# First expert of a mixture-of-experts stage: its tokens in halves, its first weight residuals on another engine, and the stores and shares around the gathers in another order

**Profiler page.** How to read it: one execution, slowest core, us unless ns; L and a number is a source line. 1 busy time by engine, 2 the same in 40 slices (tenths; PEclk the granted TensorE clock), 3 DMA queues, 4 the chain that set the end, 5 groups by cost and what they waited for, 6 DMA issues and landing times.

```text
span 1015.0 us, 15189 instructions
## 1 busy us (share of the span) xinstructions
PE 952.6 (94%) x5102; PEld 788.0 (78%) x5102; DVE 830.8 (82%) x1213; ACT 649.1 (64%) x910; POOL 256.3 (25%) x337
## 2 busy tenths in 40 slices
PE   4999989999999999999969999898999999999992
PEld 3898868677888888888749988687888888888881
DVE  7977657679989989899884686488999898998995
ACT  4345631067888888888744456215888888888871
POOL 1433333441111111110323233335311111111021
PEclk8999989979999999999979999999999999999996
DMA  9854831389999999999983134419999999999873
GB/s 353 275 153 137 262 132 63 132 314 385 366 366 367 362 359 370 365 369 342 239 281 132 41 128 137 169 52 347 381 379 374 377 363 358 377 373 352 312 212 108
DMA packets 118318, 278.28 MB, mean 274 GB/s; under 512 B 8771, under 2 KB 11067, under 8 KB 118238
## 3 DMA queue, kind: packets, MB, share of 16 engines
q1 hardware_dynamic: 99648, 240.40, 65.8%
q0 software_dynamic: 11040, 21.14, 7.4%
q10 hardware_dynamic: 7566, 15.96, 4.5%
HBM read 266.51 MB, written 30.37 MB: 293 GB/s over the span
## 4 chain that ended last, share of the span: by engine, by line
PE 82%; DVE 9%; DMA 3%; issue 2%; ACT 2%; POOL 2%; DVEq 0%; SPq 0%; ACTq 0%; POOLq 0%
PE PS L1000 23%; PE PS L673 12%; PE PS L1005 11%; PE PS L1044 11%; PE PS L1048 6%; PE PS L985 3%; PE PS L850 2%; PE PS L851 2%; PE PS L852 2%; PE PS L1024 1%; DMA xs<-H 1%; DVE H L1635 1%; PE PS L764 1%; DVE w_lo L1288 1%; POOL D4lo L2350 1%
## 5 line engine op out<-in xcount | busy, mean ns | idle before, releaser
L1501 DVE TENSOR_TENSOR w_lo<-ring,w_hi 128x1024 fp32r<-128x1024 f32 x256 | 303.1, 1233 | 42.4 <-ACT w_hi L2035 38.8
L2035 ACT ACTIVATE w_hi<-ring 128x1024 fp32r<-128x1024 f32 x256 | 260.8, 1058 | 45.4 <-PE PS L1048 27.0
L1000 PE MATMUL PS<-w_hi,x_hi 128*128 128x512 f32 x512 | 164.2, 402 | 1.7 <-ACT x_hi L2019 1.7
L1005 PE MATMUL PS<-w_lo,x_hi 128*128 128x512 f32 x512 | 161.8, 397 | 0.2 <-DVE w_lo L1501 0.2
L1000 PE MATMUL PS<-w_hi,x_lo 128*128 128x512 f32 x512 | 160.7, 395 | 1.1 <-DVE x_lo L1491 1.1
L1508 DVE TENSOR_TENSOR w_lo<-ring,w_hi 128x1024 fp32r<-128x1024 f32 x128 | 154.4, 1220 | 4.3 <-ACT w_hi L2048 4.3
L2048 ACT ACTIVATE w_hi<-ring 128x1024 fp32r<-128x1024 f32 x128 | 135.3, 1059 | 30.3 <-PE PS L1005 28.6
L1000 PEld LDWEIGHTS PS<-w_hi,x_lo 128*128 128x128 f32 x512 | 96.7, 189 | 24.3 <-DVE x_lo L1491 1.5
L2366 POOL DMA_INDIRECT M<-xs,idx x30 | 52.2, 1740 | 249.3 <-PE PS L985 214.7
L1005 PEld LDWEIGHTS PS<-w_lo,x_hi 128*128 128x128 f32 x512 | 96.2, 188 | 23.1 <-DVE w_lo L1501 0.9
L1000 PEld LDWEIGHTS PS<-w_hi,x_hi 128*128 128x128 f32 x512 | 94.1, 189 | 22.4 <-issue 1.8
(11 more groups left out here) (276 smaller groups left out, 1613.2 us busy)
## 6 DMA issues: line engine op xcount, KB each, us to landing
ring<-in_w_gate SPq DMA_DIRECT2D x32, 2048.0 KB, 16.2
ring<-in_w_down SPq DMA_DIRECT2D x32, 2048.0 KB, 15.9
ring<-in_w_up SPq DMA_DIRECT2D x32, 2048.0 KB
ring<-in_w_in SPq DMA_DIRECT2D x8, 2048.0 KB, 17.8
ring<-in_w_out SPq DMA_DIRECT2D x4, 2048.0 KB, 8.8
ys<-H SPq DMA_DIRECT2D x2, 3072.0 KB, 20.0
H<-ys POOLq DMA_DIRECT2D x12, 512.0 KB, 8.2
M<-in_cache_k ACTq DMA_DIRECT2D x8, 512.0 KB, 3.8
```

The lines of the kernel that those rows point to most:

```text
L1000: pe.matmul(PS[:, n, :], x[:, c:c + P], w_hi[j][:, k * 512:(k + 1) * 512], start=(j == 0 and k == 0 and x is x_hi[par]), stop=False)
L1005: mm = pe.matmul(PS[:, n, :], x_hi[par][:, c:c + P], lo[:, k * 512:(k + 1) * 512], start=False, stop=(j == 3 and k == 1))
L1501: dve.tensor_tensor(lo, w, w_hi[j][:, :].bitcast(F32), ALU.subtract).then_inc(up_lo, 1)
L2035: act.activation(w_hi[j][:, :], quarter(3 * par + n, j)[0], ACT.Copy).then_inc(up_hi, 1)
```

**Timings so far.**

| what | value |
|---|---|
| runs of before | 1014.87, 1012.64, 1014.95 us |
| the profiled execution | 1016.76 us, its span 1015.0 us |
| TensorE busy | 952.6 us (94%) |
| VectorE, ScalarE, GpSimd busy | 830.8, 649.1, 256.3 us |
| first layer: last exponential, on ScalarE | 203.29 to 203.70 |
| first layer: roundings of the first expert's weights | from 207.26, 2.95 us for three quarters |
| first layer: the expert's first matmul | 213.35 |
| first layer, TensorE clock by 2 us from 204 | 1.00, 0.85, 0.50, 0.50, 0.50, 0.50, 0.59, 1.00 |
| second layer, TensorE clock by 3 us from 693 to 720 | 1.00 throughout; 0.50 from 689 to 691 |
| second layer: rows of the last two tiles stored | issued 690.66, landed 701.18 |
| second layer: indices for the gathers | 700.81 |
| one one-hot pair in `seat` (L1444) | 0.48 us |
| the reduction L1466 during a 1.5 us GpSimd operation | 0.14 us |

**Computes.**

```python
def moe_ffn(h, router_w, router_b, w_gate_l, w_up_l, w_down_l):
    ...
    probs = jax.nn.softmax(jnp.einsum('nd,de->ne', xf.astype(jnp.float32), router_w.astype(jnp.float32)), axis=-1)
    sel = (probs + router_b.astype(jnp.float32)).reshape(-1, N_EXPERT_GROUPS, EXPERTS_PER_GROUP)
    group_score = jnp.sum(lax.top_k(sel, TOP_K)[0], axis=-1)
    g_idx = jnp.argmax(group_score, axis=-1)
    in_group = jnp.take_along_axis(sel, g_idx[:, None, None], axis=1)[:, 0]
    _, e_local = lax.top_k(in_group, TOP_K)
    ...
    for e in range(N_EXPERTS):
        hid = jax.nn.silu(xf @ w_gate_l[e]) * (xf @ w_up_l[e])
        y = y + combine[:, e:e + 1] * (hid @ w_down_l[e]).astype(jnp.float32)
    return y.reshape(B, T, D).astype(h.dtype)
```

**Modification.** The kernel does the same computation. The first expert's x of each layer is rounded and subtracted in two halves, with a semaphore each, and its first four quarter products wait for the halves. ScalarE rounds the first two quarters of the first expert's weights right after the last exponential, ahead of the copy of the last head's keys, and stores the keys after the halves of x. The residuals of these two quarters are subtracted by GpSimd (`early_rest`) where VectorE did it. `w_hi[1]` lies in another buffer. VectorE makes a tile's one-hot rows while the next tile's exponential runs. TensorE turns the last head's keys ahead of `first_x` of the last tile but one, turns the second expert's x after two quarters of the second matrix, and leaves the gates of the last two tiles to `last_share`. GpSimd stores the rows of the last two tiles without the share between them, and works out both shares behind the gather of the third expert.

```diff
@@ -257,7 +257,8 @@
         x_lo = [rounded("x_lo0", "N", 3840, 1024), rounded("x_lo1", "DD", 0, 1024)]
-        w_hi = [rounded(f"w_hi{i}", "QK", SUB * i, SUB) for i in range(3)] + [rounded("w_hi3", "N", 2816, SUB)]
+        w_hi = [rounded(f"w_hi{i}", buf, at, SUB) for i, (buf, at) in
+                enumerate((("QK", 0), ("N", 2816), ("QK", SUB), ("QK", 2 * SUB)))]
         w_lo = rounded("w_lo", "ring", 0, SLOTS * CH)
@@ -653,12 +656,13 @@
 
-                n = len(order(LN1[l])) - 1
-                j = order(LN1[l])[n]
-                pe.wait_ge(shared, 4 * l + n + 1)
-                for k in range(2):
-                    mm = pe.matmul(PS[:, 5, 0:NE], hot[k][0:TN[j], j, :], vals[0:TN[j], j, k, 2 * NE:3 * NE],
-                                   start=(k == 0), stop=(k == 1))
+                last = len(order(LN1[l])) - 1
+                for n in (last - 1, last):
+                    j = order(LN1[l])[n]
+                    pe.wait_ge(shared, 4 * l + n + 1)
+                    for k in range(2):
+                        mm = pe.matmul(PS[:, 5, 0:NE], hot[k][0:TN[j], j, :], vals[0:TN[j], j, k, 2 * NE:3 * NE],
+                                       start=(n < last and k == 0), stop=(n == last and k == 1))
                 mm.then_inc(share_ps, 1)
@@ -965,12 +971,12 @@
                 keys_turned(l, (2,))
+                keys_turned(l, (3,))
                 first_x(l, last - 1)
-                keys_turned(l, (3,))
                 rank(l, last)
...
                 pe.wait_ge(hot_done, 4 * l + last + 1)
-                index_part(l, last - 1, key_bank(l) + 1, True)
+                index_part(l, last - 1, key_bank(l) + 1, False)
                 index_part(l, last, key_bank(l) + 1, False).then_inc(idx_ps, 1)
@@ -986,20 +992,29 @@
 
-                def up_half(i, par, n, js):
+                def up_half(i, par, n, js, by_halves=False):
 
...
                         lo = quarter(3 * par + n, j)[1]
+                        if by_halves and j == 0:
+                            pe.wait_ge(xt_half_hi, l + 1)
+                        if by_halves and j == 2:
+                            pe.wait_ge(xt_hi, E + 1)
                         pe.wait_ge(up_hi, 8 * E + 4 * n + j + 1)
                         for x in (x_hi[par], x_lo[par]):
-                            if n == 0 and j == 0 and x is x_lo[par]:
+                            if by_halves and j == 0 and x is x_lo[par]:
+                                pe.wait_ge(xt_half_lo, l + 1)
+                            elif n == 0 and j == (2 if by_halves else 0) and x is x_lo[par]:
                                 pe.wait_ge(xt_lo, E + 1)
...
                                           start=(j == 0 and k == 0 and x is x_hi[par]), stop=False)
-                        pe.wait_ge(up_lo, 8 * E + 4 * n + j + 1)
+                        if by_halves and j < 2:
+                            pe.wait_ge(early_lo, 2 * l + j + 1)
+                        else:
+                            pe.wait_ge(up_lo, 8 * E + 4 * n + j + 1)
                         for k in range(2):
@@ -1106,10 +1121,12 @@
                     E = 16 * (rb + r)
-                    pe.wait_ge(xt_hi, E + 1)
-                    up_half(0, 0, 0, range(4))
+                    if not seated:
+                        pe.wait_ge(xt_hi, E + 1)
+                    up_half(0, 0, 0, range(4), by_halves=seated)
+                    up_half(0, 0, 1, range(2))
                     turn_x(0, 1)
-                    up_half(0, 0, 1, range(4))
+                    up_half(0, 0, 1, range(2, 4))
                     pe.wait_ge(xt_hi, E + 2)
@@ -1400,6 +1417,8 @@
                 dve.tensor_reduce(negmax[p, j:j + 1], lgt[p], X, ALU.max, negate=True).then_inc(lg_max, 1)
+                if n >= 1:
+                    made_hot(l, n - 1, placed_at)
                 dve.wait_ge(ex_done, 4 * l + n + 1)
@@ -1427,6 +1446,16 @@
 
+            def made_hot(l, n, placed_at):
+
+                j = order(LN1[l])[n]
+                p = slice(0, TN[j])
+                after(placed_at)
+                for k in range(2):
+                    last = dve.tensor_scalar(hot[k][p, j, :], CT[p, C_IOTA:C_IOTA + P], place[p, j, k:k + 1], None,
+                                             ALU.is_equal)
+                last.then_inc(hot_done, 1)
+
             def seat(l, n):
@@ -1439,13 +1468,11 @@
                 dve.sem_inc(rank_read, 1)
-                then(dve.tensor_reduce(place[p, j, :], wide2[p], X, ALU.add))
-                for k in range(2):
-                    last = dve.tensor_scalar(hot[k][p, j, :], CT[p, C_IOTA:C_IOTA + P], place[p, j, k:k + 1], None,
-                                             ALU.is_equal)
-                last.then_inc(hot_done, 1)
+                placed_at = did(dve.tensor_reduce(place[p, j, :], wide2[p], X, ALU.add))
                 if n + 1 == len(order(LN1[l])):
+                    made_hot(l, n, placed_at)
                     then(dve.tensor_tensor(counts[p], rank, mask[p, j, :], ALU.add))
+                return placed_at
 
@@ -1606,10 +1643,15 @@
 
-                split_up(0, 0, 0, range(3))
-                turned(0, 0)
                 if seated:
+                    dve.sem_inc(up_lo, 2)
+                    split_up(0, 0, 0, range(2, 3))
+                    turned_half(0)
                     partial = did(index(rb, 0, key_bank(l) + 1))
+                    turned_half(1)
+                else:
+                    split_up(0, 0, 0, range(3))
+                    turned(0, 0)
                 pair(0, True, False)
@@ -2019,6 +2060,16 @@
 
+                def turned_half(half):
+
+                    if half == 0:
+                        act.wait_ge(xt_half_ps, l + 1)
+                    else:
+                        act.wait_ge(xt_ps, E0 + 1)
+                    c = slice(512 * half, 512 * half + 512)
+                    act.activation(x_hi[0][:, c], PS[:, 2 + half, :], ACT.Copy
+                                   ).then_inc(xt_half_hi if half == 0 else xt_hi, 1)
+
                 def split_up(i, par, n, js):
@@ -2110,8 +2161,16 @@
 
-                split_up(0, 0, 0, range(3))
-                turned(0, 0)
+                if seated:
+                    split_up(0, 0, 0, range(2))
+                    k_rows(l, (3,))
+                    split_up(0, 0, 0, range(2, 3))
+                    turned_half(0)
+                    turned_half(1)
+                    k_stored(l)
+                else:
+                    split_up(0, 0, 0, range(3))
+                    turned(0, 0)
                 pair(0, True, False)
@@ -2237,11 +2296,11 @@
                     p = slice(0, TN[j])
+                    if n == last:
+                        k_rows(l, (2,))
                     act.wait_ge(lg_max, 4 * l + n + 1)
...
                                    accum_out=esum[p, j:j + 1]).then_inc(ex_done, 1)
-                k_rows(l, (2, 3))
-                k_stored(l)
                 moe_round(l, rb, 0, True)
@@ -2389,6 +2448,12 @@
 
+            def early_rest(l, rb, j):
+
+                w, lo = quarter(0, j)
+                pool.wait_ge(up_hi, 128 * rb + j + 1)
+                pool.tensor_tensor(lo, w, w_hi[j][:, :].bitcast(F32), ALU.subtract).then_inc(early_lo, 1)
+
             def moe_round(l, rb, r, first):
@@ -2402,6 +2467,7 @@
                     if e == 2 and first:
+                        share(l, len(order(LN1[l])) - 2)
                         share(l, len(order(LN1[l])) - 1)
@@ -2466,9 +2532,12 @@
                     if n >= 1:
-                        share(l, n - 1)
+                        if n + 1 < len(tiles):
+                            share(l, n - 1)
                         rows_out(l, n - 1)
                 rows_out(l, len(tiles) - 1)
+                early_rest(l, rb, 0)
+                early_rest(l, rb, 1)
                 pool.wait_ge(xg_zero, l + 1)
```

More of the change, by code:

```diff
@@ L346, in program @@
         seat0_done, shared = sem("seat0_done"), sem("shared")
+        xt_half_ps, xt_half_hi, xt_half_lo, early_lo = (
+            sem("xt_half_ps"), sem("xt_half_hi"), sem("xt_half_lo"), sem("early_lo"))
         pool_past_wait = sem("pool_past_wait")
@@ L939, in first_x @@
                                    skip_group_check=True)
+                    if n + 1 == len(tiles) and k == KT // 2 - 1:
+                        mm.then_inc(xt_half_ps, 1)
                 return mm
@@ L1391, in qz_filled, with choose @@
                 last.then_inc(qz_done, 1)
-            def choose(l, n, offset_at):
+            def choose(l, n, offset_at, placed_at):
                 j = order(LN1[l])[n]
@@ L1493, in turned @@
                                       ).then_inc(xt_lo, 1)
+                def turned_half(half):
+                    if half == 0:
+                        dve.wait_ge(xt_half_hi, l + 1)
+                    else:
+                        dve.wait_ge(xt_hi, 16 * (rb + r) + 1)
+                    c = slice(512 * half, 512 * half + 512)
```

(7 more changed lines are left out.)

**Forecast.** A serial VectorE and TensorE chain between router and first expert sets the time. First layer +3.8 us, second +0.7 us, less about 0.5 us from earlier tiles and perhaps 1 us of clock: +3.0 us, 1018.0 us, range 1010.5 to 1021.5.

**After the run.** Change in run time: +1.0%.

The changed kernel takes 1025.01 us (median of four runs, 1024.46 to 1029.68) against 1014.16 us before: a ratio of 1.0105, 95% interval [1.0083, 1.0127]. It is 10.9 us slower. That of the kernel before was 2.6 us above its median, so the two traces lie closer than the medians.

What follows compares the result with a forecast made beforehand.

Steps and rivals of the forecast that it cites:

- forecast of +3.0 us: Whole kernel: the sum of both layers' losses, less earlier tiles' gain and clock absorption, makes it +3.0 us slower.
- the second layer, counted at +0.7 us: Second layer, router to first expert: mask 3.8 us later net, less 3.1 us of removed TensorE waits, leaves +0.7 us.
- the 1 us that a low clock was to absorb: TensorE idling before the first expert: a clock already low there absorbs perhaps 1 us of the loss.
- Two engines that exclude each other: Last tile's choice: GpSimd's two subtractions, 2.3 us each, block VectorE; mask about 4.3 us later, 3.8 us net of compares.
- such a fall as a risk: Second layer: longer TensorE idle could bring the clock down and add up to 4 us; not in the sum.
- gain of about 4 us "free of new costs": Router to first expert: second layer's 3.1 us of waits and 0.48 us of compares in each layer go, about 4 us.
- 0.5 us from earlier tiles: Tiles before the last one: they give back about 0.5 us.

**Why the prediction was too low: the stall was foreseen, a second cost was not, and its credits did not come.**

**The main cause.** Rounding the first two weight quarters early lets GpSimd begin its two 128x1024 subtractions in the middle of VectorE's choice for the last tile, and VectorE is held out while they run. From the maximum of the last tile's logits to the mask that says which expert a token takes, the choice takes 7.40 and 7.65 us in the two layers, 3.55 and 3.71 us before: 7.8 us in all. With the subtractions given back to VectorE alone, the kernel took 1018.1 us against the changed kernel's 1025.0 us; held on GpSimd until the seats were made, 1.0025 times the kernel before. The measured loss is 10.9 us; this cause is 6.9 us of it, and 8.4 us where the second expert's x was turned early (1022.3 to 1014.0 us).

**What the forecast of +3.0 us lacked.** Three terms of it failed above all: the later turn of the second expert's x, counted at nothing, cost 2.7 to 4.1 us; the second layer, counted at +0.7 us, lost 3.7 us up to its first expert's first matmul; and the 1 us that a low clock was to absorb did not come. With these figures in their place the sum is +9.7 to +11.1 us, an estimate; 10.9 us were measured.

**Two engines that exclude each other: right.** The prediction took this from one pair of rows of the kernel before, a 128x2 operation of VectorE that lasted 2.28 us beside a 2.70 us subtraction of GpSimd, and from their size it estimated 2.3 us for each new subtraction and a mask 4.3 us later. Measured were 2.33 us and 3.85 and 3.94 us. Less the half microsecond of the one-hot compares that is 3.3 and 3.4 us, where the prediction had 3.8 us. The Trainium skill, SBUF — State Buffer, section "Who interferes with whom", says that a VectorE instruction with two SBUF inputs contends with a GpSimd one that reads SBUF, and that one with a single input outside the two-port modes does not. Of a VectorE instruction in a two-port mode, which it says a `tensor_scalar` can enter, it says that whichever of the two issues first has the shared pair of ports for the whole instruction, and the other blocks. The trace agrees: a 16x4 operation with two inputs took 2.19 us and a tensor_scalar of 16x4 2.09 us, and the one-input reduction between them 0.14 us.

**The late turn of the second expert's x: missed.** The change moves this turn, a transpose on TensorE, behind two quarters of the second matrix. The prediction does not mention the move and so counted nothing for it. But in ScalarE's order of work the rounding of that x stands ahead of the silu and of the second expert's weight roundings. ScalarE stood 2.66 us for it in the first layer, and TensorE later 1.32 us for a weight rounding. With the turn alone put back the kernel took 1022.3 us, 2.7 us less than the changed one; with the residuals also back on VectorE, putting the turn back brought 4.1 us (1018.1 to 1014.0 us). That is about half of the 7.0 us between the forecast of 1018.0 us and the measured 1025.0 us.

**The second layer, where a mask 3.8 us later less 3.1 us of waits was to leave +0.7 us: failed.** The waits of TensorE for x_hi, x_lo and the gather (1.68, 1.05 and 0.34 us before) did go. But `first_x`, the sixteen matmuls that put the last tile's tokens in the first expert's seats, ran at the lower of the two clock levels, 3.75 us against 2.02 us before, after TensorE had stood 3.53 us for the mask; the prediction named such a fall as a risk and left it out of the sum. From the mask to the expert's first matmul the layer took 6.11 us against 5.74 us before, where the prediction had the wait for x_hi come off. Up to that matmul the layer lost 3.7 us. Behind it the 1.4 us of the other two waits were won, and the late turn took more: the stretch to the third expert's turn grew by 0.9 us. With the stalls gone by putting the residuals back on VectorE, `first_x` took 2.02 us. With the turn put back as well it took 3.53 us again, at a granted clock of 0.50, though the mask was not late, so a late mask isn't the only thing that brings the clock down, and how much of the 1.7 us belongs to the change is open.

**About 1 us absorbed by a clock that is low anyway: not seen.** In the first layer the mask came 1.22 us later and the first matmul 1.21 us later, with `first_x` at 3.75 us in both.

**The gain of about 4 us "free of new costs", and 0.5 us from earlier tiles: not found in the time.** The one-hot compares did leave the chain: the way from the seats of the last tile but one to the last tile's maximum is 0.53 and 0.55 us shorter in the two layers. Nothing was seen beyond that from earlier tiles. With halves, early roundings and early one-hot rows but neither cost, the kernel took 1014.0 us against 1014.7 us of before (ratio 0.9998, [0.9982, 1.0013]). In that kernel's trace the third expert's turn of the first layer was 4.2 us earlier than before and that of the second layer 2.1 us earlier; the end of the span was 0.7 us earlier. Of the 4.2 us, 1.9 us were there at 138.7 us, before any changed instruction had run, with TensorE's clock at 1.00 from 134 to 136 us against 0.57 before, and 0.5 us more by the seats of the earlier tiles. From those seats on, the first layer won 1.8 us, with `first_x` at 2.02 us against 3.75 us before. The second layer lost 1.1 us, with `first_x` at half speed and the gather's wait back (1.17 us). At the end 1.4 us went as the last rows read back from DRAM landed 10.0 us after their issue, against 8.9 us before. Where the 0.9 us between the layers went was not isolated.

**The later shares: left out of the sum, and no cost in the changed kernel.** With the share of the last tile but one back in the tile loop the kernel took 1025.7 us, against the changed kernel's 1025.0 us. With the early turn alone put back, TensorE waited 1.36 us in the second layer for GpSimd's gates of the last two tiles. That is about what separates the 2.7 us won there from the 4.1 us won with the residuals back on VectorE; no run shows that it is the reason.

**What to carry to other kernels.**

Before work is handed to an engine that looks idle, lay its operations over what the critical engine does at that very time: two 2.3 us subtractions on GpSimd during a chain of 0.2 us operations on VectorE made it 3.9 us longer in each layer, and a wait that put the same subtractions behind that chain brought it back to its old length. When a producer's step is moved later, follow every engine that takes its result in order: here one turn, two quarters later, held a rounding, a silu and the next expert's weights. A gain at the start of a stage is only a gain if nothing later takes it back; measure the harmless half of a change by itself. And before a difference between two traces is put down to a change, look how far apart they are where no changed instruction has run: here up to 2.2 us.

**What the runs showed of the hardware.**

Which operations were held up beside GpSimd did not go by their size. Beside a running subtraction of GpSimd, MATCH_VALUE_LOAD and FIND_INDEX8 of 128x8 took 0.09 and 0.17 us and a reduction 0.14 us, while the CAST of 128x2 right behind them, with one input and two elements a row, took 2.01 us and a 128x32 operation with two inputs 2.29 us. The kind alone does not settle it either: in the kernel before a CAST of a single element took 0.14 us beside GpSimd's scaling of H.

Two subtractions issued back to back on GpSimd stopped a chain of seventeen short operations on VectorE twice, once for each. In the first layer the operation that was held ended with the first subtraction, a reduction went by in 0.14 us beside the second, and the next operation was held until that one ended; in the second layer the CAST ended with the first subtraction and the operation right behind it with the second. Together they cost the chain 3.85 and 3.94 us for two subtractions of 2.33 us. GpSimd is held up in its turn: with the subtractions kept back until the seats were made, its second one took 3.33 us in place of 2.33 us while VectorE ended a residual.

The clock of the same stretch differs between kernels that differ little. The sixteen matmuls of the last `first_x` in the first layer took 3.75 us before and in the changed kernel, and 2.02 us in both kernels with the residuals back on VectorE. The second layer's took 2.02 us with the residuals on VectorE and 3.53 us once the turn was put back too.
